# Four edits to a hybrid conv/attention denoising step: start-up order, two diagonal buffers, prompt keys earlier, own tiles for the last residual

### What does this kernel compute?

```python
for i in range(DEPTH):                                # DEPTH = 4
    shift, scale, gate = ada_params(c, ada_w[i], ada_b[i])   # silu(c) @ w + b, w 1024 x 3072
    h = modulate(x, norm_g[i], shift, scale)
    if i % 2 == 0:    # a, b, z = h @ w_in; depthwise conv of 31 taps over a*sigmoid(b)
        out = conv_branch(h, ...)                     # layer_norm, silu, times silu(z), @ w_out
    else:             # 8 x 16 window on a grid of 64 columns, plus 512 cached keys, 16 heads
        q, k, v, z = na_project(h, na_w_in[j])
        att = neighbourhood_attention(q, k, v, cache_k[:, j], cache_v[:, j], na_rpb[j])
        out = (att * jax.nn.silu(z)) @ na_w_out[j]
    x = x + gate[:, None] * out
y_sample = rms_norm(x, final_g)
```

### Which lines change?

1. **Start.** `norm_head` of tile 0 stands ahead of the four `ada` steps, that of tile 1 stays behind them. Weight loads of index above 4 are held back until a marker step `go` behind the first `norm_tail`; the wait for the third tile of x is gone.
2. **Conv layers.** A second buffer for the diagonal blocks at byte 16384 (where `XT[1]` is), so `dg` n waits for `conv` n-2; the first two are built ahead of the turns. The taps are loaded by ACT behind `conv` n-2, not by SP. `lsq` of chunk n-1 comes ahead of `conv` n, one turn earlier than before. The `ada` steps are spread by a floor instead of a ceiling: in layer 0 that is 1, 1, 1, 1, 2, 2 instead of 2, 2, 1, 1, 1, 1; in layer 2 it stays 1 a turn. `z` is dealt 3, 3, 4, 6.
3. **Attention layers.** In `items` the prompt keys come first behind the first `v` steps, `vp` 0 ahead of `q`, `vp` 1 behind it.
4. **The last layer.** Tiles 0 to 3 get places of their own for x, four areas of 8 KB a partition in `HT`, loaded once the last projection is done; tiles 4 and 5 stay in `XT[0]` and `XT[1]`. Output chunks of tile 2 no longer wait for the last unit.

```diff
@@ with_loads
-    later = []
+    later, held, gone = [], [], False
     for k, s in enumerate(steps):
+        if s["k"] == "go":
+            out, held, gone = out + held, [], True
...
+            elif not gone and w > NWB:
+                held.append(dict(k="wload", idx=w, part=0, parts=1))
@@ order
         yield dict(k="conv0", i=0, ulast=-1)
+        yield from self.norm_head(-1, 0, 0)
         for _ in range(4):
             yield self.ada_step()
-        for ti in range(2):
-            yield from self.norm_head(-1, ti, ti)
+        yield from self.norm_head(-1, 1, 1)
@@ conv_layer
-        yield dict(k="dg", i=i, n=0, xu=self.xuser[2])
+        for n in range(2):
+            yield dict(k="dg", i=i, n=n, xu=self.xuser[2 - n])
...
-            if n >= 2:
-                yield dict(k="lsq", i=i, n=n - 2)
...
-                yield from itertools.islice(zs, 5 if n == 6 else 4)
+                yield from itertools.islice(zs, 3)
             if n >= 2:
                 yield dict(k="lst", i=i, n=n - 2, bsum=bsum, bsq=bsq)
-            if n == NCH - 1:
+            if n >= 1:
                 yield dict(k="lsq", i=i, n=n - 1)
             yield from self.conv(i, n)
-            if n + 1 < NCH:
-                yield dict(k="dg", i=i, n=n + 1, xu=None)
+            if n + 2 < NCH:
+                yield dict(k="dg", i=i, n=n + 2, xu=None)
             todo = [a for a in self.ada if a[0] <= i + 1]
-            for _ in range(-(-len(todo) // (6 - n)) if n < 6 else 0):
+            for _ in range(len(todo) // (6 - n) if n < 6 else 0):
                 yield self.ada_step()
-        yield from itertools.islice(zs, 3)
+        yield from itertools.islice(zs, 4)
@@ items
+        self.ko += 1
+        out.append(dict(k="kk", i=i, n=n, ti=-1, w=wa, ko=self.ko))
         for ti in range(len(K_TILES[i])):
...
+        for h in range(2):
+            if n % 2 == 0:
                 self.ko += 1
                 out.append(dict(k="vp", i=i, n=n, h=h, w=wa, ko=self.ko))
+            if h == 0:
+                out += [dict(k="q", ...) for ti in ...]
@@ out_na
-        tiles = [(4, 0), (5, 1), (0, 0), (1, 1), (2, 2), (3, 0)]
+        tiles = [(4, 0), (5, 1)] + ([(0, 0), (1, 1), (2, 2), (3, 0)] if i == 1 else [(t, 3 + t) for t in range(4)])
...
+            if i == 3 and idx < 4:
+                yield dict(need=need, cost=0, steps=[self.xload(i, idx, 3 + idx, after=(("projdone", i),))])
@@ sp_program, act_program
-                elif k == "dg" and 1 <= s["n"] < NCH - 1:
-                    i, m = s["i"], s["n"] + 1
-                    sp.wait_ge(("dg", i, m - 2))
-                    sync.dma_start(out=DWV[m % 2], in_=dwv_d[i // 2, m])...
+                elif k == "dg" and s["n"] >= 2:
+                    i, m = s["i"], s["n"]
+                    ac.wait_ge(("dg", i, m - 2))
+                    scalar.dma_start(out=DWV[m % 2], in_=dwv_d[i // 2, m])...
@@ pool_program
-                    elif idx == NWB + 1:
-                        po.wait_ge(("xl", -1, 2))
...
-                        po.wait_ge(("convdone", i, n - 1))
+                        po.wait_ge(("convdone", i, n - 2))
```

31 lines of the change are left out of this document (13 added, 18 removed).

### What did one profiled run look like?

One profiled execution on the slowest core, in us unless ns is written; L12 is line 12 of the kernel. 1 busy time (PEld: TensorE's weight loads), 2 busy tenths in 40 slices (PEclk: granted clock), 3 DMA queues, 4 the chain that ended last, 5 costly groups with the idle time before them and its releaser, 6 DMA issues.

```text
span 2074.2 us, 39588 instructions; the slowest of 8 cores (2042.9 to 2074.2 us)
## 1 busy us (share of the span) xinstructions
PE 1665.5 (80%) x12268; PEld 1090.7 (53%) x12268; DVE 1138.0 (55%) x2320; ACT 968.6 (47%) x2072; POOL 606.8 (29%) x667
## 2 busy tenths in 40 slices
PE   1597978878789979798777989698868879888675
PEld 1454545556446555464555555466635546464454
DVE  0352223665377877777773324056536766768553
ACT  0531123444467766776563212145436656667321
POOL 1133664332514131141001355542251314140000
PEclk9998988987899999999898999789788989899866
DMA  8739774576465574767646588425446676764423
GB/s 154 186 95 177 174 145 128 138 141 135 105 100 103 97 121 82 108 111 94 131 126 149 126 171 179 101 85 139 119 88 95 101 105 100 113 102 77 115 82 102
DMA packets 330906, 248.98 MB, mean 120 GB/s; under 512 B 224976, under 2 KB 303056, under 8 KB 325584
## 3 DMA queue, kind: packets, MB, share of 16 engines
q0 software_dynamic: 35088, 95.22, 27.1%
q1 hardware_dynamic: 245696, 91.85, 23.5%
q10 hardware_dynamic: 49920, 59.38, 8.8%
HBM read 207.79 MB, written 54.59 MB: 126 GB/s over the span
## 4 chain that ended last, share of the span: by engine, by line
PE 44%; DMA 19%; issue 11%; DVE 11%; ACT 6%; POOL 5%; SPq 3%; DVEq 1%; ACTq 0%; POOLq 0%
DMA ARENA<-ARENA 7%; PE PS L1145 6%; PE PS L1068 5%; PE PS L1166 5%; PE PS L1155 3%; PE PS L1177 3%; PE PS L1113 2%; DMA WB<-ada_w 2%; PE PS L1078 2%; DMA ARENA<-xs 2%; DMA ARENA<-dwv 2%; PE PS L1048 2%; DVE ST L1598 2%; PE PS L1216 2%; PE PS L1057 2%
## 5 line engine op out<-in xcount | busy, mean ns | idle before, releaser
L1437 ACT ACTIVATE ARENA<-PS,ST 128x896 bf16<-128x896 f32 (+1 forms) x296 | 291.1, 984 | 180.5 <-DVE ST L1598 85.0
L1598 DVE TENSOR_REDUCE ST<-PS 128x1 f32<-128x896 f32 (+1 forms) x296 | 313.6, 1059 | 61.8 <-PE PS L1216 58.0
L1145 PE MATMUL PS<-GT,WB 128*128 128x256 bf16 (+3 forms) x1536 | 252.6, 323 | 31.5 <-DVE ARENA L1572 21.1
L1068 PE MATMUL PS<-HT,WB 128*128 128x400 bf16 (+3 forms) x1152 | 224.2, 356 | 2.8 <-ACT HT L1302 1.8
L1166 PE MATMUL PS<-HT,WB 128*128 128x512 bf16 (+1 forms) x896 | 202.6, 372 | 15.8 <-ACT SQ L1406 15.8
L1145 PEld LDWEIGHTS PS<-GT,WB 128*128 128x128 bf16 x1536 | 159.1, 108 | 105.5 <-issue 49.2
L991 POOL DMA_DIRECT2D ARENA<-GT x256 | 139.5, 564 | 197.4 <-ACT GT L1361 184.0
L1609 DVE TENSOR_SCALAR ARENA<-ARENA,ST 128x896 bf16<-128x896 bf16 (+2 forms) x424 | 160.7, 398 | 35.5 <-DVE ST L1604 0.5
L1214 PE MATMUL PS<-ARENA,IDB 128*128 128x384 bf16 (+1 forms) x296 | 99.2, 335 | 100.6 <-ACT ARENA L1437 52.9
L928 POOL TENSOR_TENSOR ARENA<-ARENA,MK 128x5120 bf16<-128x5120 f32 x16 | 142.3, 8894 | 128.7 <-DMA ARENA<-dwv 79.3
L1068 PEld LDWEIGHTS PS<-HT,WB 128*128 128x128 bf16 x1152 | 113.3, 100 | 104.9 <-issue 12.8
(11 more groups left out here) (113 smaller groups left out, 2824.6 us busy)
## 6 DMA issues: line engine op xcount, KB each, us to landing
WB<-ada_w POOLq DMA_DIRECT2D x18, 1024.0 KB, 11.3
ARENA<-GT POOLq DMA_DIRECT2D x176, 48.0 KB, 2.8
ARENA<-tm POOLq DMA_DIRECT2D x16, 480.0 KB, 5.9
ARENA<-xs SPq DMA_DIRECT2D x4, 1616.0 KB, 13.5
ARENA<-xs ACTq DMA_DIRECT2D x4, 1600.0 KB, 11.1
xsd<-ARENA ACTq DMA_DIRECT2D x4, 1600.0 KB, 8.5
WB<-cab POOLq DMA_DIRECT2D x6, 1024.0 KB, 10.9
ARENA<-ada_w POOLq DMA_DIRECT2D x24, 256.0 KB, 4.7
```

Of the source, the lines that this page charges most:

```text
L1068: mm = tensor.matmul(PS(bank[0])[:, :nt], lhsT=WB[w % NWB][:, c, col0:col0 + 128], rhs=HT[:, c, t0:t0 + nt], start=(c == 0), stop=(c == NC ...
L1145: mm = tensor.matmul(PS(bank[0])[:, :nt], lhsT=WB[w % NWB][:, n, (m % 4) * 128:(m % 4 + 1) * 128], rhs=rhs, start=(n == 0), stop=(n == NCH ...
L1437: scalar.activation(out=P[u % 4][:, 0:x["nk"]], in_=ps[:, 0:x["nk"]], func=AF.Exp, bias=STT[u % 4][:, 0:1], scale=1.0, accum_out=STT[u % 4 ...
L1598: vector.reduce_max(out=STT[u % 4][:, 0:1], in_=ps[:, 0:x["nk"]], axis=AX.X, negate=True).then_inc(*up("max", ("max", u)))
```

### How fast was the old version?

| | us |
|---|---|
| median of 3 runs | 2087.37 |
| lowest and highest | 2085.21 to 2103.17 |
| profiled execution, device time | 2075.81 |
| its span, slowest core (5) | 2074.2 |
| spans of the 8 cores | 2042.9 to 2074.2 |
| mean granted TensorE clock of core 5 | 0.897 |

### Did it help?

The edit saved 3.1% of the run time.

The changed kernel took 2032.5 us as the median of its first runs, against 2095.3 for the kernel before in the same job: a ratio of 0.969, 95% interval 0.959 to 0.979. So it is faster by some 54 to 65 us, where 89 were forecast. The direction and the range held; the gain was two thirds of the forecast one. (Single disturbed runs of all kernels, up to 2174 us, are left out of all ratios but counted in all medians, so a median can stand above what its ratio says.)

What follows compares the result with a forecast made beforehand. PE sets the pace, busy 1665.5 of 2074.2 us, its waits costing idle time and a lower clock after. Start 2, conv turns 42, attention starts 14 and end 31 make 89 off 2087.4: 1998 us, range 1970 to 2036.

Steps and rivals of the forecast that it cites:

- The start: First norm of x: PE spreads it at 62.2 in place of 64.38, a gain of 2 us, at worst 2 lost.
- the last byte of all four lands no sooner: Start: fourth x tile goes out 2 us earlier, three weight blocks 2 us later, so together they land no earlier.
- the 42: Turns of both conv layers: waits and low clock removed less new waits, 42 us gained, ends 11 and about 60.
- less 9 and 3: New waits in conv turns: 9 us at layer 2's chunk 5 sums with low clock, 3 before the last two sums.
- I take 20, so it lands 38 us after `conv` 4: End of layer 0's turns: three blocks take 20 us, so PE waits 14 us (9 to 22) for the last.
- The starts of attention: First units of both attention layers: earlier prompt keys gain 14 us, ends 8 and 19; 5 to 6 stay at the second.
- Between the chunks: Attention layers: no unit waited for the keys, so their new place gives and costs nothing, 3 us either way.
- The end: Last layer: four waits for x tiles go and the clock rises, 31 us gained, ends 15 and 40.
- The taps by ACT: Conv turns: landing taken as 9.4 us, bounds 2.3 and 20.6; with 2.3 the 42 would be 52.
- The clock did not fall with density: Rival, whole kernel: denser work lowers the granted clock, 2117 us at a mean of 0.84; chance 0.03.
- The DMA engines do not bound the turns: Rival, conv turns: DMA engines set the pace, the conv gain falls to 11, 2029 us; chance 0.2.
- The units did not bound the end: Rival, last layer: the units' chain sets the pace, the end gives 10 us, 2019 in total; chance 0.06.

Runs made afterwards that it cites:

- taps_act: The kernel before with only the taps issued by ACT in place of SP: 2061.5 us, 0.9929 of the kernel before.
- taps_sp: The changed kernel with only the taps of chunks 2 to 7 issued by SP again: 2084.0 us, 0.9944 of the kernel before.
- old_turns: The changed kernel with all of part 2 (conv layers) undone: 2057.4 us, 0.9874 of the kernel before.
- same: The changed kernel, unaltered, measured again: 2025.1 us, 0.9738 of the kernel before.
- mix3: The changed kernel with old start, new item order for chunk 0 alone, layer 0 `ada` steps 1, 1, 1, 2, 2, 1: 2006.7 us, 0.9661 of before.
- ada_ceil: The changed kernel with only the `ada` steps dealt by the ceiling again: 2046.8 us, 0.9821 of the kernel before.

### Why was the prediction right, and where it was not?

- **Direction and range**: right. The gain was 54 to 65 us of the forecast 89. Layer 2's turns, the starts of attention and the end gave what they said or nearly; the misses are the start, layer 0's turns, and a stretch costed at 0: 5, 11 and 12 us.
- **The start, +2 forecast, -3 measured.** The first half was right: the first spread came at once behind the sums, 2.1 and 2.4 us earlier in the two executions, counted from the first `ada` step. The failed step is "the last byte of all four lands no sooner", which was taken as no loss. The three blocks are held back behind the second power step and so go out 2.8 us later, counted from the same point: 61.69 - 22.55 = 39.14, where before it was 61.48 less the 25.13 of this row of PE's timeline before,

```profile
25.13 0.99 PE L1029 MATMUL PS<-SCT,WB 128*128 128x2 bf16 x32 [25.13 <-DMA WB<-ada_w]
```

  which is 36.35. The tile, issued earlier, still lands with the blocks. The forecast had this as the lower end of the term, -2.
- **Turns of layer 2, part of the 42: the size right, the reason only in part.** Of the 42 some 21 fell to this layer (by the rows of core 5: 28.2 of waits and 5 of clock less 9 and 3), and 21 were measured. Means of 8 cores: waits 30.3 to 14.5, matmuls 138.1 to 134.7 busy, clock 0.913 to 0.946. That the squares stood in a queue on POOL was right. But the forecast gave the gain to squares one turn ahead and blocks two turns ahead, and no share to the taps' queue. That queue alone, in the kernel before, brings 19 of the 21 (taps_act), and everything else of part 2 without it brings 2 us or nothing (taps_sp, 167.5 against 169.6 before and 166.5 in old_turns). On top of the queue the rest adds little in this layer: 150.3 in taps_act, 148.0 and 149.5 in the changed kernel, 145.2 to 153.5 over all kernels with both. So the agreement of the number is in part luck.
- **Turns of layer 0: 10 measured where the rest of the 42, 21, was forecast.** The mis-sized term is "I take 20, so it lands 38 us after `conv` 4": `conv` 4 ends at 232.6 and the block lands at 280.3, 48 us after. The first of the three blocks went out at 252.25, 19.6 behind `conv` 4, where 18.3 was taken, and PE asked for the last at 256.1, 23.4 behind it, where 24 was; but from the first issue to the last landing the three took 28 us, where I took 20. The wait was 24.23 and 24.8 us on core 5, and 17.9 and 17.4 as the mean of the cores, in place of 14. And what was removed was less in the mean than on core 5: 15.1 and 10.2 in place of 18.3 and 11.5. The terms were summed from the slowest core's rows, whose waits were above the others'. The mean of the new wait hides two sizes: 18.3 to 24.8 us on six cores of each execution, 5.4 to 8.8 on the other two. This is one of the two, core 6, POOL and then PE:

```profile
244.30 1.12 POOL L905 DMA_DIRECT2D WB<-cz  x2
253.76 0.53 POOL L905 DMA_DIRECT2D WB<-ada_w  x1 [8.34 <-PE PS L1068]
266.77 0.99 PE L1029 MATMUL PS<-SCT,WB 128*128 128x2 bf16 x32 [6.13 <-DMA WB<-ada_w]
```

  There the third block left 9 us behind the first instead of 1.1, and still landed 22.5 us after it. On all cores of both executions it is 22 to 28 us from the first issue to the last landing, and 35 to 48 from the end of `conv` 4 to the landing, around the forecast 38.
- **The starts of attention: 14 forecast, 17 measured** (7.8 and 8.9 from the first `v` step to the first unit, with waits of none and 4.09 us where none and 5 to 6 were forecast). Right, a little low.
- **Between the chunks, 0 forecast (3 either way), 12 lost in layer 1.** This is the other step that failed: "no unit waited for the keys, so their place costs and gives nothing there". No unit waits for the keys now either. But the moved items displace others between the units. The price is spread over small waits and longer matmuls, with the clock's mean at 0.944 in place of 0.956, and which of the moved items causes it is open; the same edit in layer 3 costs 2 us or nothing.
- **The end: 31 forecast, 30 measured.** Right in its parts as well: four waits gone, and the matmuls of the stage 83.03 us busy at a clock of 0.85, against 96.32 at 0.74 in the same stretch before:

```profile
1930.90:2074.20 143.30, 96.32 (x775) 73.38 (x775) 64.35 (x150) 30.89 (x50) 6.04 (x6) 0.74 0.31 92
```

- **The taps by ACT.** The row of before left open whether they land faster. In the changed kernel they do not at the median: 9.8 us on core 5 against 9.4; the slowest took 15.5 against 20.6. The Trainium skill, "DMA: Bandwidth & Descriptors", section "Rules for kernel authors", says that spreading DMAs over issuing engines does not help bandwidth and saves issue time alone. The landing times of *same* and taps_sp, one edit apart, agree with it; those of taps_act, 2 to 3 us below the kernel before, do not quite, and no run separates the queue from the moment at which the loads leave. What counted here is when the load is issued: on SP it takes 0.37 us to issue but stands behind the waits of 16 others. The forecast described that late issue and gave it no price of its own.
- **The rivals.** The clock did not fall with density: it rose from 0.897 to 0.910 on core 5. The DMA engines do not bound the turns in layer 2 (148 and down to 145 us), but in layer 0 PE waits for blocks however the steps are dealt (mix3, ada_ceil), and whether the engines or POOL's queue hold them back is open. The units did not bound the end: it gave 30 us, not the 10 of that rival.

### What carries over to other kernels?

A DMA that one engine waits for belongs on a queue that is free when its buffer is: here not the time that it flies but the time that it stood behind others' waits set its price. Cut the profile into stages on all cores before and after, not only at the places that the change means to help; an edit applied to every repetition for the sake of the first may lose in the others what it wins there. And a step that runs earlier on an in-order engine brings its own wait forward: give the ones behind it a buffer, or leave it where its data is ready.

### What was not expected of the hardware?

- A matmul stretch ran at a granted clock of 1.00 with PE busy for all of 65 us, while the DMA engines were 0.85 busy.
- Three blocks of 1 MB that left within 1.1 us, with streams beside them, landed within 28 us; over all cores of two executions it was 22 to 28 us, also where the third left 9 us behind the first.
- One load of 160 KB a turn, moved from SP's queue to ACT's, was worth 15 us with the old turns and 43 with the new ones. Its landing time was 2 to 3 us shorter in the first case and the same in the second.
